# Channel normalisation turned tile by tile through TensorE, with the output weights split in the same stage

**Trace summary.** The page is one execution under the profiler, slowest core; times in us unless marked ns, Lnnn a source line. Parts: engine busy times, 40 slices in busy tenths (PEclk is TensorE's granted clock), DMA queues, the critical chain, the costliest instruction groups (busy, mean ns, idle before and its releaser), DMA issues. The chain is left out here.

```text
span 3712.6 us, 51846 instructions
## 1 busy us (share of the span) xinstructions
PE 3332.8 (90%) x18952; PEld 2779.3 (75%) x18952; DVE 2570.6 (69%) x3997; ACT 2031.1 (55%) x2806; POOL 353.3 (10%) x302
## 2 busy tenths in 40 slices
PE   9996659779999999996996899999959999999993
PEld 7873338679999999995883455657859999999992
DVE  3688975767667676665766788875676676766765
ACT  3116752256666666552346788872246566666654
POOL 0000000011101111101220000000011011111102
PEclk9997989889999999998997999999979999999996
DMA  3101202378877777754322110004277777777864
GB/s 125 35 27 41 66 25 114 119 243 255 253 248 241 246 254 251 234 170 146 113 88 79 41 38 19 23 12 138 108 230 251 253 238 246 257 247 236 257 221 156
DMA packets 360951, 588.77 MB, mean 159 GB/s; under 512 B 17664, under 2 KB 283904, under 8 KB 359296
## 3 DMA queue, kind: packets, MB, share of 16 engines
q1 hardware_dynamic: 339584, 511.69, 41.0%
q0 software_dynamic: 14336, 50.34, 6.2%
q10 hardware_dynamic: 6912, 25.17, 1.7%
HBM read 505.36 MB, written 78.64 MB: 157 GB/s over the span
## 5 line engine op out<-in xcount | busy, mean ns | idle before, releaser
L1186 PE MATMUL h_ps<-xT,high 128*128 128x384 f32 x3584 | 1066.1, 360 | 2.7 <-DVE xT L1308 2.7
L1304 DVE TENSOR_TENSOR low<-raw,high 128x2048 fp32r<-128x2048 f32 x384 | 876.9, 2284 | 154.9 <-ACT high L1248 148.0
L1187 PE MATMUL h_ps<-xT,low 128*128 128x192 f32 x3584 | 905.4, 253 | 0.0
L1248 ACT ACTIVATE high<-raw 128x2048 fp32r<-128x2048 f32 x384 | 733.0, 1910 | 284.4 <-PE yp_ps L1219 176.3
L1187 PEld LDWEIGHTS h_ps<-xT,low 128*128 128x128 f32 x3584 | 684.6, 191 | 1.3
L1186 PEld LDWEIGHTS h_ps<-xT,high 128*128 128x128 f32 x3584 | 675.6, 188 | 4.8 <-issue 3.4
L1364 DVE TENSOR_TENSOR gate_up<-h_ps,cross 128x384 f32<-128x384 f32 x256 | 142.8, 558 | 309.1 <-ACT cross L1267 309.1
L1267 ACT ACTIVATE cross<-h_ps 128x384 f32<-128x384 f32 x256 | 125.6, 491 | 278.8 <-PE h_ps L1190 278.7
L200 DVE SCALAR_TENSOR_TENSOR cat<-glu,taps,cat 128x264 f32<-128x264 f32 (+28 forms) x412 | 248.0, 671 | 0.0
L1861 DVE TENSOR_REDUCE col<-s_ps 128x1 f32<-128x1024 f32 (+1 forms) x192 | 200.5, 1044 | 63.1 <-PE s_ps L1807 62.6
L1904 ACT ACTIVATE p<-s_ps,col 128x1024 f32<-128x1024 f32 (+1 forms) x192 | 186.5, 971 | 57.8 <-DVE col L1861 57.8
(11 more groups left out here) (253 smaller groups left out, 6006.6 us busy)
## 6 DMA issues: line engine op xcount, KB each, us to landing
raw<-moe_w_gate SPq DMA_DIRECT2D x128, 1024.0 KB, 5.3
raw<-moe_w_up SPq DMA_DIRECT2D x128, 1024.0 KB, 7.7
raw<-moe_w_down SPq DMA_DIRECT2D x128, 1024.0 KB, 8.6
rows_x<-x ACTq DMA_DIRECT2D x24, 512.0 KB, 2.6
rows_acc<-ax ACTq DMA_DIRECT2D x24, 512.0 KB, 2.7
r<-rows_acc SPq DMA_DIRECT2D x24, 512.0 KB, 4.2
rows_qT_parts<-q_turned SPq DMA_DIRECT2D x12, 1024.0 KB, 4.0
q<-rows_qT_parts SPq DMA_DIRECT2D x24, 512.0 KB, 3.6
```

Source lines behind the costliest of these rows:

```text
L1186: nc.tensor.matmul(ps, wh[:, n, k, :], xT[:, u, k, :, :].rearrange("p s n -> p (s n)"), start=(k == 0), stop=False)
L1187: nc.tensor.matmul(ps[:, 0:SLOTS], wl[:, n, k, :], xT[:, u, k, 0, :], start=False, stop=False)
L1248: nc.scalar.activation(split_view(high, at), piece_view(at), ACT.Copy).then_inc(high_ready, 1)
L1304: nc.vector.tensor_tensor(split_view(low, at), piece_view(at), split_view(high, at).bitcast(F32), ALU.subtract).then_inc(low_ready, 1)
```

**Old kernel.**

| | us |
|---|---|
| measured time, median of 3 runs | 3722.72 |
| profiled execution, span | 3712.6 |
| PE busy | 3332.8 (90%) |
| DVE busy | 2570.6 (69%) |
| ACT busy | 2031.1 (55%) |
| stage of `norm_channels`, first instruction to the start of the next stage | 502.18 to 541.52 |
| `L685`, `L694` PE in that stage | 502.44 to 527.66 |
| last Silu in that stage ends (`L720`) | 540.81 |
| first product of the output projection starts (`L864`) | 545.52 |

**Computes.**

```python
def layer_norm(x, g, b):
    mu = jnp.mean(xf, -1, keepdims=True)
    var = jnp.mean(jnp.square(xf - mu), -1, keepdims=True)
    return ((xf - mu) * lax.rsqrt(var + LN_EPS)) * g + b

def conv_branch(u, gate, w, b, g, beta):
    h = u * jax.nn.sigmoid(gate)
    h = lax.conv_general_dilated(h, ...) + b      # depthwise, width 31, 512 channels
    return jax.nn.silu(layer_norm(h, g, beta))    # over the 512 channels of a token

def mixer_conv_window(...):
    ...
    return jnp.concatenate([conv_out, attn_out], axis=-1) @ w_out   # (1536 x 1024) @ (1024 x 1024)
```

**Modification.**

`norm_channels` works on tiles of 128 tokens. TensorE turns the four channel blocks of a tile into one of four accumulators (`f_ps`), tokens on partitions; VectorE takes mean and variance with `bn_stats` and `bn_aggr`, GpSimd raises the variance to -0.5, VectorE makes the bias (`shift`) for a tile ahead of the statistics of the tile two further on, and ScalarE applies scale and bias to the tile. TensorE turns it back into one of two accumulators (`b_ps`), and ScalarE applies Silu to two tiles at once into `cat`. Between these, ScalarE makes the high parts of the output weights, from before the first tile up to the sixth, and VectorE the low parts, in the last eight tiles. `project_out` for the first layer takes the split weights as given (`SPLIT`). Removed lines of `norm_channels` stand above and are left out here.

```diff
@@ -636,89 +636,130 @@
                 out(TILES - 1)
-def norm_channels(c, m, acc, cat):
+def norm_channels(c, m, cat, early, wh, wl):
     nc = c.nc
+    PAIRS, AHEAD = TILES // 2, 4
     with c.stage():
         par = c.sb("conv_par", [P, 2, CT])
...
+        ident, half = c.sb("ident", [P, P]), c.sb("minus_half", [P, 1])
+        stats, mv = c.sb("stats", [P, AHEAD, 6]), c.sb("mv", [P, AHEAD, 5])
+        row = c.sb("row", [P, 2, CONV])
+        f_ps, b_ps = [c.ps(f"f_ps{n}", CONV) for n in range(AHEAD)], [c.ps("b_ps0", CT * 2 * P), c.ps("b_ps1", CT * 2 * P)]
+        ident_in, par_in, const, dve = c.sem("ident_in"), c.sem("par_in"), c.sem("const"), c.sem("dve")
+        turned, var_ready, rstd_ready, bias_ready, normed, returned, cat_ready = (
+            c.sem(n) for n in ("turned", "var_ready", "rstd_ready", "bias_ready", "normed", "returned", "cat_ready"))
+        w_high, w_low = c.sem("w_high"), c.sem("w_low")
+        def as_raw(k, view):
+            return view.rearrange("p (j n) -> p j n", n=early[k].shape[2])
         with c.block() as block:
             @block.sync
             def _(sp):
+                sp.dma_start(ident[:], m["ident"]).then_inc(ident_in, 16)
                 for n, name in enumerate(("conv_g", "conv_beta")):
...
+                    sp.dma_start(par[:, n, :], m[name]).then_inc(par_in, 16)
             @block.gpsimd
             def _(pool):
...
+                pool.memset(half[:], -0.5).then_inc(const, 1)
+                pool.wait_ge(const, 1)
+                for t in range(TILES):
+                    pool.wait_ge(var_ready, t + 1)
+                    pool.tensor_tensor(mv[:, t % AHEAD, 3:4], mv[:, t % AHEAD, 2:3], half[:], ALU.pow).then_inc(rstd_ready, 1)
+            @block.tensor
+            def _(pe):
+                def turn(t):
+                    if t >= AHEAD:
+                        pe.wait_ge(normed, t - AHEAD + 1)
+                    for ct in range(CT):
+                        last = nc.tensor.transpose(f_ps[t % AHEAD][:, ct * P:(ct + 1) * P], cat[:, ct, t * P:(t + 1) * P], ident[:])
+                    last.then_inc(turned, 1)
+                def turn_back(t):
+                    pair, side = t // 2, t % 2
+                    pe.wait_ge(normed, t + 1)
+                    if pair >= 2:
+                        pe.wait_ge(cat_ready, pair - 1)
+                    for ct in range(CT):
+                        at = ct * 2 * P + side * P
+                        last = nc.tensor.transpose(b_ps[pair % 2][:, at:at + P], row[:, side, ct * P:(ct + 1) * P], ident[:])
+                    last.then_inc(returned, 1)
+                pe.wait_ge(ident_in, 16)
+                for t in range(AHEAD):
+                    turn(t)
+                for t in range(TILES):
+                    turn_back(t)
+                    if t + AHEAD < TILES:
+                        turn(t + AHEAD)
             @block.vector
             def _(v):
                 s = Steps(v, dve)
...
+                def measure(t):
+                    of = mv[:, t % AHEAD, :]
+                    v.wait_ge(turned, t + 1)
+                    if t >= AHEAD:
+                        v.wait_ge(normed, t - AHEAD + 1)
+                    s.link(nc.vector.bn_stats(stats[:, t % AHEAD, :], f_ps[t % AHEAD][:]))
+                    s.link(nc.vector.bn_aggr(of[:, 0:2], stats[:, t % AHEAD, :]))
+                    nc.vector.tensor_scalar(of[:, 2:3], of[:, 1:2], LN_EPS, None, ALU.add).then_inc(var_ready, 1)
+                def shift(t):
+                    of = mv[:, t % AHEAD, :]
+                    v.wait_ge(rstd_ready, t + 1)
+                    nc.vector.scalar_tensor_tensor(of[:, 4:5], of[:, 0:1], -1.0, of[:, 3:4], ALU.mult, ALU.mult).then_inc(bias_ready, 1)
+                def low(k):
+                    v.wait_ge(w_high, k + 1)
+                    nc.vector.tensor_tensor(as_raw(k, wl[:, k, :]), early[k], as_raw(k, wh[:, k, :]).bitcast(F32), ALU.subtract).then_inc(w_low, 1)
+                measure(0)
+                measure(1)
+                for t in range(TILES):
+                    shift(t)
+                    if t + 2 < TILES:
+                        measure(t + 2)
+                    if t >= TILES - KD:
+                        low(t - (TILES - KD))
+                v.wait_ge(w_low, KD)
             @block.scalar
             def _(act):
...
+                def normalise(t):
+                    of = mv[:, t % AHEAD, :]
+                    act.wait_ge(bias_ready, t + 1)
+                    if t >= 2:
+                        act.wait_ge(returned, t - 1)
+                    nc.scalar.activation(row[:, t % 2, :], f_ps[t % AHEAD][:], ACT.Identity, bias=of[:, 4:5], scale=of[:, 3:4]).then_inc(normed, 1)
+                def silu(pair):
+                    act.wait_ge(returned, 2 * pair + 2)
                     for ct in range(CT):
...
+                        last = nc.scalar.activation(cat[:, ct, pair * 2 * P:(pair + 1) * 2 * P], b_ps[pair % 2][:, ct * 2 * P:(ct + 1) * 2 * P], ACT.Silu,
+                                                    bias=par[:, 1, ct:ct + 1], scale=par[:, 0, ct:ct + 1])
+                    last.then_inc(cat_ready, 1)
+                def high(k):
+                    nc.scalar.activation(as_raw(k, wh[:, k, :]), early[k], ACT.Copy).then_inc(w_high, 1)
+                high(0)
+                high(1)
+                for t in range(TILES):
+                    normalise(t)
+                    if t < KD - 2:
+                        high(t + 2)
+                    if t == 0:
+                        act.wait_ge(par_in, 32)
+                    if t >= 3 and t % 2:
+                        silu((t - 3) // 2)
+                silu(PAIRS - 1)
+                act.wait_ge(cat_ready, PAIRS)
@@ -771,13 +812,14 @@
             steps.settle()
 
 
-def project_out(c, m, layer, early, x_src, cat, picks, spare):
+def project_out(c, m, layer, early, x_src, cat, picks, spare, wh=None):
 
     nc = c.nc
     with c.stage():
-        EARLY = len(early)
+        EARLY, SPLIT = len(early), wh is not None
         raw = c.sb("w_raw", [P, 2, D]) if EARLY < KD else None
-        wh = c.sb("w_high", [P, KD, D], F32R)
+        if not SPLIT:
+            wh = c.sb("w_high", [P, KD, D], F32R)
         wl = spare[:, 0:KD * D].rearrange("p (k n) -> p k n", k=KD)
         wr = c.sb("router", [P, KD, EXPERTS])
         ident = c.sb("ident", [P, P])
@@ -869,7 +911,7 @@
                 def step(at, product, following, normed, routed):
                     before, old = at.next(-1), at.next(-2)
                     if product:
-                        products(at, 0, not normed)
+                        products(at, 0, not normed and not SPLIT)
                     if routed:
                         pe.wait_ge(xT_ready, old.t + 1)
                         pe.wait_ge(prob_ready, old.t + 1)
@@ -935,13 +977,16 @@
 
                 v.sem_inc(res_done, 2)
                 v.sem_inc(prob_ready, 1)
-                for k in range(KD):
-                    v.wait_ge(w_high, k + 1)
-                    if k and EARLY:
-                        v.wait_ge(w_low, k)
-                    nc.vector.tensor_tensor(as_raw(k, wl[:, k, :]), raw_weight(k), as_raw(k, wh[:, k, :]).bitcast(F32), ALU.subtract).then_inc(w_low, 1)
-                    if k == 0:
-                        low(Tile(0, 0))
+                if SPLIT:
+                    low(Tile(0, 0))
+                else:
+                    for k in range(KD):
+                        v.wait_ge(w_high, k + 1)
+                        if k and EARLY:
+                            v.wait_ge(w_low, k)
+                        nc.vector.tensor_tensor(as_raw(k, wl[:, k, :]), raw_weight(k), as_raw(k, wh[:, k, :]).bitcast(F32), ALU.subtract).then_inc(w_low, 1)
+                        if k == 0:
+                            low(Tile(0, 0))
                 picks.clear(nc, s).then_inc(blank, 1)
                 v.wait_ge(tables_in, 64)
                 steps_of(step)
@@ -985,12 +1030,15 @@
                 act.sem_inc(rT_done, 1)
                 for u in range(2):
                     act.sem_inc(x1_out[u], 32)
-                for k in range(KD):
-                    if k >= EARLY:
-                        act.wait_ge(w_in[k], 32)
-                    nc.scalar.activation(as_raw(k, wh[:, k, :]), raw_weight(k), ACT.Copy).then_inc(w_high, 1)
-                    if k == 0:
-                        high(Tile(0, 0))
+                if SPLIT:
+                    high(Tile(0, 0))
+                else:
+                    for k in range(KD):
+                        if k >= EARLY:
+                            act.wait_ge(w_in[k], 32)
+                        nc.scalar.activation(as_raw(k, wh[:, k, :]), raw_weight(k), ACT.Copy).then_inc(w_high, 1)
+                        if k == 0:
+                            high(Tile(0, 0))
                 steps_of(step)
                 for u in range(2):
```

(22 more changed lines are left out.)

**Outcome.** The edit hardly moved the run time (-0.29%).

The changed kernel takes 3708.74 us (median of 8 runs, 3705.92 to 3710.67) against 3720.06 us for the kernel before beside it (median of 8 runs, 3715.08 to 3723.07). The ratio is 0.9971 with a 95% interval of 0.9962 to 0.9981: faster by 11.3 us, with 7 to 14 us inside the interval. The forecast was 3715 us, with a range from 3709.5 to 3719.5. It was counted from 3722.72 us, the median of three executions of the kernel before; the eight executions beside the changed kernel have their median 2.7 us lower.

What follows compares the result with a forecast made beforehand. The prediction took latency between barriers, not a full engine, as the bound where the change acts, with VectorE pacing the new normalisation. Gains of 4.4 + 1.1 + 2.3 = 7.8 us gave 3715 us, range 3709.5 to 3719.5.

Steps and rivals of the forecast that it cites:

- VectorE sets the pace: Normalisation stage: VectorE needs 1.5 us per tile, 18.4 for 12 tiles, plus 9.8 for eight low parts, so 28.2 us.
- The term before the first statistics: Start of the normalisation stage: the identity's transfer and the first transposes take about 3.7 us.
- VectorE's sum: Normalisation stage: 3.7 + 28.2 - 1.2 + 3.5 = 34.2 us against 38.6, so 4.4 us gained.
- ScalarE is close, but not above: Normalisation stage: ScalarE has about 27 us (normalising 7, Silu 10, high parts 8.3, table load 1.3).
- the forecast's own tail: End of normalisation: normalising the last tile 0.65, turning it back 1.0, Silu on two tiles 1.9, together 3.5 us.
- a gain of 1.1 + 2.3 us in the projection: Layer 1 projection: the high part ahead of the activations goes (1.1); the first 48 matmuls no longer wait for weights (2.3).
- The predicted 13.2: Projection's first tile: without waits for weights its 48 matmuls take about 13.2 us instead of 15.5.
- the 10 assumed: Before the projection: TensorE still idles about 10 us, so its clock should rise as late as before.
- The rival: Normalisation: accumulators don't hide a tile's 4.5 us chain; the stage takes 54 us, the kernel about 3735; slower had chance 0.04.

**Why the prediction was right in direction and too small.**

**The main cause.** The kernel is faster because the normalisation through transposes no longer makes its engines wait for one another through three large chunks, and spares VectorE half of its work. The old stage took 39.3 us: in each chunk VectorE subtracted the mean, took a reciprocal of 3.34 us and multiplied, 24.7 us busy in all, and it waited 10.9 us of the stage for TensorE's means. With the new normalisation alone, and the weights split where they were, VectorE was busy for 12.7 us and TensorE for 14.1 (21.4 before); ScalarE had 20.8 us to do, more than its 18.8 before, but almost without waits behind the first tile. The stage took 27.4 us and the kernel 3706.06 us against 3718.1 of the kernel before on that chip, a ratio of 0.9971 (0.9960 to 0.9981). That is the ratio of the whole change. With the splits moved alone, in the old normalisation, the kernel took 3717.67 us, a ratio of 1.0000 (0.9991 to 1.0010). How much of the gain comes from less work and how much from shorter waits, no run separates.

**The sum.** The forecast gain was 7.8 us; the two touched stages together went from 228.0 to 218.3 us in the profiled executions, 9.7 us less, and the medians are 11.3 apart, with 7 to 14 in the interval. The kernel's 3708.74 us lie 6.3 below the 3715 forecast. Of these, 2.7 are the starting point (3722.72 us, from three executions, where eight gave 3720.06), 1.9 the touched stages (1.5 in the normalisation, some 0.3 in the projection), and 1.6 stay open: they are within the interval, and stages with unchanged instructions differ by up to 3.9 us between executions. So the steps that failed below explain the smaller part of the miss in time, and the gain of 7.8 us itself lies inside the interval.

**"VectorE sets the pace", at 1.5 us per tile: this step failed.** Some 0.3 us of gaps between VectorE's dependent small operations had been added to durations that already hold them. It took 1.07 us per tile, 503.77 to 504.84 us, with four operations of 0.69, 0.18, 0.15 and 0.15, whose records overlap (their sum is 1.17). So VectorE had 21.9 us of work in the stage, the low parts included, and not 28.2. With the low parts taken out of the stage, 9 us of VectorE's work, it shrank by only 1.4 us, from 33.4 to 32.0. The term before the first statistics was too long as well: 3.7 us assumed, 2.5 measured (500.23 to 502.75). With the measured values in it, VectorE's sum would end at 2.5 + 21.9 - 1.2 + 3.5 = 26.7 us, while the last Silu ended at 32.5. That the forecast said 34.2, only 1.7 more, was luck: an engine priced too high stood in for the one that really sets the end. The stage was predicted to win 4.4 us and won 5.9.

**"ScalarE is close, but not above": this step failed with it.** ScalarE sets the pace: 28.3 of 33.4 us busy, and idle only for 2.7 us before the first tile and 1.4 late in the stage. The prediction had 27 us for it, with 7 for normalising, 10 for Silu, 8.3 for high parts and 1.3 for the table load. These groups took 9.4, 11.5, 8.4 and 1.3, together 30.6, of which 28.3 remain as busy time because the records of neighbours overlap. Nor was its wait for the first tile added, which VectorE's sum had. Normalising took 0.80 us per tile, where the 7 us are 0.58 each and the forecast's own tail has 0.65; Silu on two tiles took 1.9, as the tail had it, but six times that are 11.4 and not 10. The kernel before had the better price: its Silu on 512 columns, with scale and bias read per partition, took 0.80, while its square root, with a bias only, took 0.69. The Trainium skill, page "ScalarE: Activation LUTs", section "What ACT_TABLE_LOAD costs", gives 186 ns + 0.833 ns per element, and about 93 ns more for each scale or bias that is read per partition. By that an estimate for 512 elements with both is 798 ns; this trace agrees, with a mean of 795. That ScalarE paces is shown by its lack of idle time, by the low parts whose removal brought so little, and by its table load: put ahead of the first tile, into idle time, the load of 1.28 us made the stage 2.1 us shorter (33.4 to 31.3, one profiled execution; 1.3 of it is the load, the rest less idle time late in the stage), where a stage held by VectorE would have stayed. VectorE has its part at the start: in the kernel with the new normalisation alone ScalarE waited 0.9 us for it between the first four tiles.

**The moved splits, counted as a gain of 1.1 + 2.3 us in the projection: right there, and paid for in the stage before.** The first product came 1.1 us earlier after the start of the stage (2.88 us instead of 4.00), and the first tile took 13.1 us from it instead of 15.6, so 2.4. The predicted 13.2 held because the clock did nearly as assumed: TensorE was granted 1.2 GHz for 4.8 us behind the first product before and for 4.1 after, and 2.4 GHz from there on. It did so although TensorE had been idle for 6.3 us and not for the 10 assumed. The agreement is in part luck: with the splits moved alone the clock rose only after 5.65 us, and the same first tile took 13.85 us.

But 8.4 us of high parts lie in the stream of the engine that paces the normalisation. Moving both halves of the splits made that stage 6.0 us longer (27.4 to 33.4) and the projection 3.6 shorter (188.5 to 184.9). The prediction priced the new stage as a whole and never asked what it would be without the splits; by the traces the change would be some 2.4 us better without them. With the high parts moved and the low parts left in the projection the stage took 32.0 us, so the high parts account for 4.6 of the 6.0. The clocked times agree but don't settle it: that kernel took 3708.16 us, beside 3706.06 for the one that moves neither, on one chip and with overlapping ranges, and the ratio of the whole change to the kernel before is the same 0.9971 as without moved splits.

**The rival, that tiles go nearly one after another through the engines (3735 us): did not happen.** With four accumulators, ScalarE had only 1.4 us of idle time behind the first tile, so the chain of a tile was covered but for that.

**What to carry to other kernels.**

When a stage is rebuilt as a pipeline of several engines, add up each engine's instructions with the price of the same operand forms in the old trace, and take the largest sum plus the idle time before the first tile. Durations of small dependent operations already held their gaps here: they added up to 1.17 us where the tiles followed each other every 1.07. Work that is moved into a stage is free only on an engine that doesn't pace it: the same splits cost nothing beside the old normalisation (39.3 and 39.4 us) and 6.0 us beside the new one. A change with two parts deserves a look at each alone, since one of them can carry everything. And a forecast in absolute time is no better than its starting point: here the median of three executions lay 2.7 us above that of eight.

**What the runs showed of the hardware.**

GpSimd's power on a single column took 0.55 us in each tile of the two kernels without low parts in the stage. In the changed kernel it took 0.55 us in six tiles, and 1.46 us in the other six, which all began while VectorE subtracted two operands from SBUF. The timeline of one of them:

```profile
511.69 1.22 DVE L720 TENSOR_TENSOR spare<-early_weights,w_high 128x1024 fp32r<-128x1024 f32 x1
...
511.86 1.46 POOL L671 TENSOR_TENSOR mv<-mv,minus_half 128x1 f32<-128x1 f32 x1 [0.62 <-DVE mv L711]
```

It ended 0.4 us after the low part (513.32 and 512.91), as if it had waited for it. The Trainium skill, page "SBUF — State Buffer", section "Who interferes with whom", says that a VectorE instruction with two inputs in SBUF contends with a GpSimd instruction that reads SBUF, and that the shared ports are an exclusive lock; these rows agree. It cost little here, since the bias of that tile is made only after the statistics of the next one: taking the low parts away, with all that they did to GpSimd, brought 1.4 us.

TensorE's clock rose while the engine did nothing but transposes. Of the kernel after, in the columns of the views above:

```profile
506.40:509.80 3.40, 3.40 (x18) 3.35 (x17) 2.02 (x9) 3.40 (x5) 1.26 (x3) 0.50 0.00 0
509.80:513.00 3.20, 1.92 (x15) 1.46 (x13) 3.06 (x10) 3.17 (x5) 1.69 (x2) 0.98 0.00 0
```

The granted clock is 0.50 (1.2 GHz) while TensorE is busy throughout, and 0.98 (nearly all 2.4 GHz) behind it; it fell back to 0.50 at about 517 us, after a stretch in which TensorE was busy for only 1.1 of 4.0 us. Four transposes took 1.06 us at the low level and 0.60 at the high one. A part of this may have reached the end of the stage: before ScalarE's late wait of 1.24 us, VectorE had itself waited 1.13 us for a tile that was turned at the low level. No run separates it.
